# Running the V projection in between the steps of the QK projection, with PSUM banks of its own

## The chip, the cores and the metric

The kernel runs on the eight cores of one Trainium2 chip. Each core does two of the sixteen sequences, with the same program, and no core talks to another. The metric is the device time of the slowest core, in microseconds (us). Names of engines in this text: PE is TensorE, DVE is VectorE, ACT is ScalarE, POOL is GpSimd, SP is SyncE.

## The reference, cut to what matters

One decoder layer: half a SwiGLU, a mixer (dilated attention on 8 heads beside an HGRN2 recurrence on 4 heads), an output projection, half a SwiGLU. The change lies ahead of the attention, where Q, K and V are made from the normalised input `h`:

```python
h = _rms_norm(x, mix_norm[layer])
proj = h @ w_in[layer]
aq, ak, av, hq, hf, hi, hg = jnp.split(proj, split_at, axis=-1)
aq = _partial_rope(_rms_norm(aq.reshape(b, s, ATTN_HEADS, HEAD_DIM), q_norm[layer]), cos, sin)
ak = _partial_rope(_rms_norm(ak.reshape(b, s, ATTN_HEADS, HEAD_DIM), k_norm[layer]), cos, sin)
av = av.reshape(b, s, ATTN_HEADS, HEAD_DIM)
attn_out = _dilated_attention(aq, ak, av)
```

Q and K are normalised per head and partly rotated. V is only projected. The attention has three dilation patterns (1, 4, 16), and the kernel wants V with its tokens gathered in three orders.

## The kernel before, in words

A core does for each of its two sequences: the first SwiGLU in two halves, the attention in two halves of four heads (`attention_half`), the recurrence (`hgrn`), the output projection, and the second SwiGLU. So `attention_half` runs four times. The normalised input lies transposed in SBUF (`hTm`, 2048 tokens by 1024), and the weights come by three DMAs on POOL's queue at the head of `attention_half`, each when the stage before has left their place in the arena.

**What sets the order.** The code calls `p.op` for every instruction; each engine gets its instructions in the order of these calls and runs them strictly in that order. Waits follow from the keys in `reads` and `writes`: an instruction waits for the last writer of what it reads and for the readers of what it overwrites. A PSUM bank has one key, `("ps", bank)`. The argument `dur` and the times that `p.op` adds up serve only a later planner (`interleave` in `hgrn`).

**The QK part.** It runs over 16 tiles of 128 tokens. `qk_mm(tt)` (L468) is 8 matmuls of 512 columns into one bank: 256 columns are Q and 256 are K. `qk_X(tt)` squares that bank on ACT (L478), sums per head on DVE (L480), takes the root on ACT (L482) and the reciprocal on DVE (L484). `qk_Y(tt)` multiplies on DVE by the reciprocal (L494) and the gain (L496), rotates with six small DVE operations (L503 to L509), copies the part that is not rotated on ACT (L511), transposes four 128-column pieces on PE (L514) into bank 6 or 7, and copies them to `qkT` on ACT (L516). The steps are called two tiles ahead for the matmuls and one tile ahead for `qk_X`. The six banks 0 to 5 go round (`rot_full`), and the slots for the intermediate results lie in the place of the third copy of V.

**The V part.** When all of that has been called, DVE sets the columns of ones in the three copies of V (L530), and 48 tiles (3 orders by 16) follow: 8 matmuls of 256 columns each (L547), and a copy out of PSUM, on ACT (L554) and DVE (L556) by turns. The banks 0 to 5 go round here too.

**The attention itself** follows: scores (L610), exponential on ACT (L616), mask on DVE (L623), and the products with V (L634). It reads `qkT` and all three copies of V.

Of the kernel before, what the change touches and what calls it, by code (L numbers as in the profile page):

```python
# [8 lines left out]
F32 = mybir.dt.float32  # L9
BF16 = mybir.dt.bfloat16  # L10
# [175 lines left out]
class Rot:  # L186
# [4 lines left out]
    def next(self):  # L191
        it = self.items[self.i % len(self.items)]
        self.i += 1
        return it


def build(stage=3, dbg=False, nseq=2):
# [21 lines left out]
    with ExitStack() as st:  # L219
# [10 lines left out]
        rt = sb("rt", [128, 1, 4, 64], F32)  # L230
# [5 lines left out]
        def carve(off, shape, dt):  # L236
            n = int(np.prod(shape[1:]))
            nb = n * (4 if dt == F32 else 2)
            assert off % 4 == 0 and off + nb <= ARENA_BYTES, (off, shape)
            a = arena[:, off // 2:(off + nb) // 2]  # L240
            if dt == F32:
                a = a.bitcast(F32)
            if len(shape) == 3:
                a = a.rearrange("p (a b) -> p a b", b=shape[2])
            elif len(shape) == 4:
                a = a.rearrange("p (a b c) -> p a b c", b=shape[2], c=shape[3])
            elif len(shape) == 5:
                a = a.rearrange("p (a b c d) -> p a b c d", b=shape[2], c=shape[3], d=shape[4])
            return a

        hTm = hTb.rearrange("p (k t) -> p k t", t=2048)
# [9 lines left out]
        A0 = 32768  # L261
        xn_m = [carve(A0 + i * 2048, [128, 1024], BF16) for i in range(2)]
        o = A0
        wqk = carve(o, [128, 8, 512], BF16); o += 8192
# [2 lines left out]
        Vaug = []  # L267
        for b in range(3):
            Vaug.append(carve(o, [128, 16, 2, 192], BF16)); o += 12288
        rden = carve(o, [128, 512], F32); o += 2048  # L270
        o += 2048
        pt = [carve(A0 + i * 1024, [128, 512], BF16) for i in range(6)]
        VA2 = A0 + 8192 + 4096 + 16384 + 2 * 12288
        qn2 = [carve(VA2 + i * 2048, [128, 512], F32) for i in range(2)]
        qr2 = [carve(VA2 + 4096 + i * 1024, [128, 512], BF16) for i in range(2)]
        rt2 = [carve(VA2 + 6144 + i * 1024, [128, 4, 64], F32) for i in range(2)]
        qn_a = carve(o, [128, 512], F32); o += 2048
        sq_a = qn_a
        qr_a = carve(o, [128, 512], BF16); o += 1024
        assert o <= ARENA_BYTES, o  # L280
        o = A0
        wi = carve(o, [128, 8, 512], BF16); o += 8192
# [24 lines left out]
        for i in range(4):  # L307
# [12 lines left out]
        p = Prog(nc)  # L320
        PSK = lambda b, h=None: [("ps", b)]
# [5 lines left out]
             reads=["cf"], writes=["lbt0"])  # L327
        p.op("dve", lambda e: e.tensor_tensor(out=lbt[:, 4:8], in0=cf[:, LBL + 4:LBL + 8], in1=cf[:, LBL:LBL + 4], op=ALU.subtract),
             reads=["cf"], writes=["lbt1"])
# [116 lines left out]
        rot_full = Rot([0, 1, 2, 3, 4, 5])  # L446
        rot_half = Rot([(b, 0) for b in range(6)])
        rot_S = Rot([4, 5, 6, 7])
        pti = [0]
        evi = [0]  # L450

        def hslot(bh):
            b, h = bh
            return psf[b][:, h * 256:(h + 1) * 256]

        def attention_half(hf):
# [5 lines left out]
            qbank = {}  # L462

            def qk_mm(tt):
                bk = rot_full.next()
                qbank[tt] = bk
                for kc in range(8):
                    p.op("pe", lambda e, kc=kc: e.matmul(psf[bk][:, :], lhsT=hTm[:, kc, tt * 128:(tt + 1) * 128], rhs=wqk[:, kc, :],  # L468
                                                       start=(kc == 0), stop=(kc == 7)),
                         reads=[("hTm", tt), ("wqk", 0), ("wqk", 1)], writes=PSK(bk))  # L470

            def qk_X(tt):
                bk = qbank[tt]
                sl = tt % 2
                qn_s = qn2[sl]
                qn3 = qn_s.rearrange("p (h d) -> p h d", d=64)
                kqn = ("qn", sl)
                p.op("act", lambda e: e.activation(out=qn_s[:, :], in_=psf[bk][:, :], func=AF.Square, scale=0.125),  # L478
                     reads=PSK(bk), writes=[kqn])
                p.op("dve", lambda e: e.tensor_reduce(out=ss8[:, sl, :], in_=qn3, axis=AX.X, op=ALU.add),  # L480
                     reads=[kqn], writes=[("ss8", sl)])
                p.op("act", lambda e: e.activation(out=rs8[:, sl, :], in_=ss8[:, sl, :], func=AF.Sqrt, bias=EPS, scale=1.0),  # L482
                     reads=[("ss8", sl)], writes=[("rs8", sl)])
                p.op("dve", lambda e: e.reciprocal(out=rs8[:, sl, :], in_=rs8[:, sl, :]), reads=[("rs8", sl)], writes=[("rs8", sl)])  # L484

            def qk_Y(tt):
# [26 lines left out]
                for j in range(4):  # L513
# [2 lines left out]
                p.op("act", lambda e: e.copy(out=qkT[:, :, tt * 128:(tt + 1) * 128], in_=psb[tb][:, 0:4, :]),  # L516
                     reads=[("ps", 6 + tb)], writes=[("qkT", tt)])

            qk_mm(0)
            qk_mm(1)  # L520
            qk_X(0)
            for tt in range(16):
                if tt + 2 < 16:
                    qk_mm(tt + 2)
                if tt + 1 < 16:
                    qk_X(tt + 1)
                qk_Y(tt)
            p.retire(["qn", "qr", "rt"])
            for b in range(3):
                p.op("dve", lambda e, b=b: e.memset(Vaug[b][:, :, :, 64:128], 1.0), writes=[("Va", b, "ones")])  # L530
            for b in range(3):
                Vv = Vaug[b].rearrange("p t a (k d) -> p t a k d", d=64)
                for tile in range(16):
                    if b == 0:
                        tok = lambda kc, tile=tile: hTm[:, kc, tile * 128:(tile + 1) * 128]
                        rk_ = [("hTm", tile)]
                    elif b == 1:
                        rho, j = tile // 4, tile % 4
                        s0 = 512 * j + rho
                        tok = lambda kc, s0=s0: hTm[:, kc, s0:s0 + 509:4]  # L540
                        rk_ = [("hTm", 4 * j + i) for i in range(4)]
                    else:
                        tok = lambda kc, tile=tile: hTm[:, kc, tile:tile + 2033:16]
                        rk_ = allhT
                    bh = rot_half.next()
                    for kc in range(8):
                        p.op("pe", lambda e, kc=kc, bh=bh, tok=tok: e.matmul(hslot(bh), lhsT=tok(kc), rhs=wv[:, kc, :], start=(kc == 0), stop=(kc == 7)),  # L547
                             reads=rk_ + [("wv", 0)], writes=PSK(*bh))
                    src = hslot(bh).rearrange("p (a k d) -> p a k d", a=2, k=2, d=64)
                    dst = Vv[:, tile, :, 0:3:2, :]  # L550
                    eng = "act" if evi[0] % 2 == 0 else "dve"
                    evi[0] += 1
                    if eng == "act":
                        p.op("act", lambda e, src=src, dst=dst: e.copy(out=dst, in_=src), reads=PSK(*bh), writes=[("Va", b, tile)])  # L554
                    else:
                        p.op("dve", lambda e, src=src, dst=dst: e.tensor_copy(out=dst, in_=src), reads=PSK(*bh), writes=[("Va", b, tile)])  # L556
            p.retire(["wqk", "wv", "qn", "qr"])
            allq = [("qkT", tt) for tt in range(16)]
            items = []
# [344 lines left out]
        for seq in range(nseq):  # L904
# [6 lines left out]
            if stage >= 2:  # L911
# [11 lines left out]
                if dbg and seq == 0:  # L923
                    p.op("sp", lambda e: e.dma_start(out=dbg_mixed[:, :, :], in_=mixedT[:, :, :]),
                         reads=[("mixedT", h, b) for h in range(12) for b in range(4)], dma=True)
                wout(ffn_norm=(stage >= 3))
                p.retire(["woA", "woB", "mixedT"])
                if stage == 2:
                    for tt in range(16):
                        p.op("sp", lambda e, tt=tt, seq=seq: e.dma_start(out=out_v[:, seq * 16 + tt, :], in_=resid[:, tt, :]),  # L930
                             reads=[("res", tt)], dma=True)
# [53 lines left out]
def run(inputs, stage=3, dbg=False, cores=NCORES, trace=False):  # L985
    key = (stage, dbg)
    if key not in _NC_CACHE:
        _NC_CACHE[key] = build(stage, dbg)
    nc = _NC_CACHE[key]
    cf, cb = make_consts(inputs)  # L990
    x = np.ascontiguousarray(np.asarray(inputs["x"], np.float32)).reshape(NCORES, TOK, D)
    shared = {
        "cf": cf, "cb": cb,
        "w_in": np.ascontiguousarray(np.asarray(inputs["w_in"], np.float32)[0]),
        "w_out": np.ascontiguousarray(np.asarray(inputs["w_out"], np.float32)[0]),
    }
    for n in ("ffn1_w1", "ffn1_w3", "ffn1_w2", "ffn2_w1", "ffn2_w3", "ffn2_w2"):
        shared[n] = np.ascontiguousarray(np.asarray(inputs[n], np.float32)[0])
    in_maps = [dict(shared, x=x[i]) for i in range(cores)]
    res = run_bass_kernel_spmd(nc, in_maps, core_ids=list(range(cores)), **({"trace": True} if trace else {}))  # L1000
    return res
# [6 lines left out]
```

How the kernel before makes its waits and increments, by code:

```python
        def run(e, eng):  # L148
            waited = {}
            for o in per[e]:
                deps = list(o.deps)
                if o in extra_wait:
                    deps.append(extra_wait[o])
                need = {}
                for d in deps:
                    if d.dma:
                        s, v = d.dsem, d.dval
                    else:
                        s, v = esem[d.eng], d.cnt
                    key = id(s)
                    if waited.get(key, 0) >= v:
                        continue
                    if key not in need or need[key][1] < v:
                        need[key] = (s, v)
                for key, (s, v) in need.items():
                    eng.wait_ge(s, v)
                    waited[key] = v
                ins = o.fn(eng)
                if o.dma:
                    ins.then_inc(o.dsem, 16)
                elif o.flag:
                    ins.then_inc(esem[e], 1)
            last = {}
            for o in per[e]:
                if o.dma:
                    last[id(o.dsem)] = (o.dsem, o.dval)
            for key, (s, v) in last.items():
                if waited.get(key, 0) < v:
                    eng.wait_ge(s, v)
```

## Time and profile before

| what | value |
|---|---|
| median of 4 runs | 4290.71 us (4289.52 to 4321.6) |
| profiled execution, its own time | 4296.1 us |
| span of its slowest core (core 2) | 4294.5 us |
| spans of the eight cores | 4253.6 to 4294.5 us |
| mean granted TensorE clock by core | 0.827 to 0.834 |
| busy share of the span: PE, DVE, ACT, POOL | 77%, 31%, 26%, 5% |
| chain of waits: PE, DVE, DMA, issue, ACT | 66%, 11%, 8%, 7%, 7% |

The profile is one execution, shown for its slowest core. A granted clock of 1.00 is 2.4 GHz and one of 0.50 is 1.2 GHz; a value between them is a stretch with some time at each. PE's matmuls are pipelined and their ends are modelled, so the busy time of a lone group contains the drain of its last matmul.

### The profile page before, as it was taken

To read this page: it belongs to the slowest core of one execution; us is meant where nothing else is said; L and a number is where in the kernel's file an instruction comes from. 1 tells how busy PE (TensorE), PEld (TensorE's weight loads), DVE (VectorE), ACT (ScalarE), POOL (GpSimd) and SP (SyncE) were. 2 spreads that over 40 slices of the span, in tenths; PEclk is the share of its full clock that TensorE was granted. 3 is DMA by queue.
4 is the path that set the end of the run, shared out by engine and by line. 5 is a ranking of instruction groups with operands and counts; after the bars stand their busy time and mean duration, and the time that the engine had idled before them with its cause. 6 is when DMAs were issued, how large, how long until landed. Compare 5 with 4: busy or idle time off the path is not lost.

```text
span 4294.5 us, 48440 instructions; the slowest of 8 cores (4253.6 to 4294.5 us)
## 1 busy us (share of the span) xinstructions
PE 3319.4 (77%) x16752; PEld 1599.4 (37%) x16752; DVE 1344.0 (31%) x2755; ACT 1128.0 (26%) x2154; POOL 208.8 (5%) x238
## 2 busy tenths in 40 slices
PE   7989867848755567989989898577497555689899
PEld 3444325416322223434434343253163222234344
DVE  2121344343234442121221213443432444321211
ACT  2201123423344421111112011234233444212010
POOL 1101000000000001001001010000000000011010
PEclk9999987567576678999999999875775676789999
DMA  9628010010120005639366170100101200066371
GB/s 180 79 40 101 11 15 1 1 15 1 18 25 8 1 10 73 89 77 142 62 131 89 31 104 10 15 1 1 15 1 18 25 8 1 10 89 88 77 102 49
DMA packets 258989, 194.63 MB, mean 45 GB/s; under 512 B 29120, under 2 KB 227904, under 8 KB 258752
## 3 DMA queue, kind: packets, MB, share of 16 engines
q0 software_dynamic: 249504, 157.30, 28.0%
q1 hardware_dynamic: 9248, 34.23, 2.3%
q8 instruction: 141, 2.31, 0.2%
q14 instruction: 96, 0.79, 0.1%
HBM read 332.02 MB, written 16.78 MB: 81 GB/s over the span
## 4 chain that ended last, share of the span: by engine, by line
PE 66%; DVE 11%; DMA 8%; issue 7%; ACT 7%; DVEq 0%; ACTq 0%; POOL 0%; POOLq 0%
PE ps L420 15%; PE ps L397 12%; PE ps L392 12%; DMA hTb<-ffn_w 7%; PE ps L634 5%; PE ps L730 5%; PE ps L547 4%; PE ps L610 4%; PE ps L886 3%; PE ps L674 1%; DVE arena L346 1%; PE ps L351 1%; DMA arena<-w_in 1%; DVE arena L496 1%; DVE arena L494 1%
## 5 line engine op out<-in xcount | busy, mean ns | idle before, releaser
L392 PE MATMUL ps<-hTb 128*128 128x512 bf16 x2816 | 681.1, 386 | 56.0 <-DMA hTb<-ffn_w 56.0
L397 PE MATMUL ps<-hTb 128*128 128x512 bf16 x2816 | 670.2, 381 | 11.3 <-DMA hTb<-ffn_w 11.3
L420 PE MATMUL ps<-arena 128*128 128x512 bf16 x2816 | 635.5, 387 | 0.0
L405 DVE TENSOR_TENSOR arena<-arena,ps 128x512 bf16<-128x512 f32 x352 | 242.1, 688 | 1062.2 <-PE ps L397 1014.0
L403 ACT ACTIVATE arena<-ps 128x512 f32<-128x512 f32 x352 | 210.2, 597 | 1038.0 <-PE ps L392 1009.2
L392 PEld LDWEIGHTS ps<-hTb 128*128 128x128 bf16 x2816 | 277.8, 99 | 399.1 <-issue 78.4
L397 PEld LDWEIGHTS ps<-hTb 128*128 128x128 bf16 x2816 | 276.2, 98 | 352.5 <-issue 26.9
L420 PEld LDWEIGHTS ps<-arena 128*128 128x128 bf16 x2816 | 278.2, 100 | 334.6 <-issue 24.3
L634 PE MATMUL ps<-arena 128*128 128x128 bf16 (+1 forms) x1968 | 256.0, 308 | 84.9 <-DVE arena L623 43.5
L424 DVE SCALAR_TENSOR_TENSOR resid<-ps,resid 128x512 f32<-128x512 f32 x128 | 88.6, 692 | 511.3 <-PE ps L420 511.3
L340 ACT ACTIVATE arena<-resid 128x1024 bf16<-128x1024 f32 x96 | 100.9, 1051 | 544.6 <-PE ps L351 193.9
L616 ACT ACTIVATE arena<-ps 128x512 bf16<-128x512 f32 x320 | 177.5, 572 | 221.0 <-PE ps L610 196.0
L730 PE MATMUL ps<-hTb,arena 128*128 128x512 bf16 x768 | 235.0, 466 | 0.0
L351 PE MATMUL ps<-cb_sb,arena 128*128 128x128 bf16 x768 | 69.9, 244 | 211.9 <-DVE arena L346 202.4
L468 PE MATMUL ps<-arena,hTb 128*128 128x512 bf16 x512 | 184.4, 528 | 59.0 <-DMA arena<-w_in 59.0
L634 PEld LDWEIGHTS ps<-arena 128*128 128x128 bf16 x1968 | 154.3, 136 | 200.3 <-issue 200.2
L805 PE MATMUL ps<-arena 64*128 64x128 bf16 x256 | 62.1, 249 | 201.2 <-DVE arena L797 110.5
L610 PE MATMUL ps<-arena 64*128 64x256 bf16 (+1 forms) x768 | 212.4, 389 | 1.4 <-DVE arena L556 1.4
L547 PE MATMUL ps<-arena,hTb 128*128 128x256 bf16 x1536 | 175.8, 279 | 0.0
L547 PEld LDWEIGHTS ps<-arena,hTb 128*128 128x128 bf16 x1536 | 165.6, 120 | 9.7
L623 DVE TENSOR_TENSOR arena<-arena,cb_sb 128x512 bf16<-128x512 bf16 x240 | 101.7, 425 | 209.7 <-ACT arena L616 207.0
L514 PE MATMUL ps<-cb_sb,arena 128*128 128x128 bf16 x256 | 31.3, 261 | 171.5 <-DVE arena L509 171.5
(103 smaller groups left out, 2698.9 us busy)
## 6 DMA issues: line engine op xcount, KB each, us to landing
hTb<-ffn_w POOLq DMA_DIRECT2D x176, 512.0 KB, 9.2
arena<-ffn_w POOLq DMA_DIRECT2D x16, 2816.0 KB, 25.9
resid<-x SPq DMA_DIRECT2D x16, 1024.0 KB, 22.9
out<-resid SPq DMA_DIRECT2D x32, 512.0 KB, 2.6
arena<-w_in POOLq DMA_DIRECT2D x12, 512.0 KB, 8.3
arena<-w_in POOLq DMA_DIRECT2D x24, 256.0 KB, 7.1
arena<-w_out POOLq DMA_DIRECT2D x4, 1024.0 KB, 8.2
arena<-w_in POOLq DMA_DIRECT2D x2, 1024.0 KB, 8.9
```

What stands on the lines that cost most here:

```text
L392: p.op("pe", lambda e, kc=kc, b1=b1, cc=cc, th=th, slot=slot: e.matmul(psf[b1][:, :], lhsT=w1s[slot][:, kc, cc * 128:(cc + 1) * 128], rhs= ...
L397: p.op("pe", lambda e, kc=kc, b3=b3, cc=cc, th=th, slot=slot: e.matmul(psf[b3][:, :], lhsT=w3s[slot][:, kc, cc * 128:(cc + 1) * 128], rhs= ...
L403: p.op("act", lambda e, b1=b1, si=si: e.activation(out=sg[si][:, :], in_=psf[b1][:, :], func=AF.Silu), reads=PSK(b1), writes=[("sg", si)])
L405: p.op("dve", lambda e, b3=b3, si=si, c=c, th=th: e.tensor_tensor(out=gT[:, c, th * 512:(th + 1) * 512], in0=sg[si][:, :], in1=psf[b3][:, ...
L420: p.op("pe", lambda e, c=c, bk=bk, t=t, dh=dh: e.matmul(psf[bk][:, :], lhsT=gT[:, c, t * 128:(t + 1) * 128], rhs=w2sb[:, c, dh * 512:(dh + ...
L468: p.op("pe", lambda e, kc=kc: e.matmul(psf[bk][:, :], lhsT=hTm[:, kc, tt * 128:(tt + 1) * 128], rhs=wqk[:, kc, :], start=(kc == 0), stop=( ...
L547: p.op("pe", lambda e, kc=kc, bh=bh, tok=tok: e.matmul(hslot(bh), lhsT=tok(kc), rhs=wv[:, kc, :], start=(kc == 0), stop=(kc == 7)), reads= ...
L610: p.op("pe", lambda e, kap=kap, qap=qap, col=col, nq=nq: e.matmul(pS[:, col:col + nq], lhsT=kap, rhs=qap, start=True, stop=True), reads=rk ...
L616: p.op("act", lambda e: e.activation(out=pt[k][:, 0:tot], in_=pS[:, 0:tot], func=AF.Exp, scale=0.125), reads=PSK(sbk), writes=[("pt", k)])
L634: p.op("pe", lambda e, oap=oap, lhs=lhs, a=a, b_=b_, off=off, first=first: e.matmul(oap, lhsT=lhs, rhs=pt[k][:, off + a:off + b_], start=f ...
L730: p.op("pe", lambda e, kc=kc, bk=bk, i=i: e.matmul(psf[bk][:, :], lhsT=wqfg2[wsl][:, kc, i, :], rhs=hTm[:, kc, cols], start=(kc == 0), sto ...
L886: p.op("pe", lambda e, kc=kc, bk=bk, tt=tt, wsb=wsb: e.matmul(psf[bk][:, :], lhsT=mixedT[:, kc, tt * 128:(tt + 1) * 128], rhs=wsb[:, kc, : ...
```

## The change

`attention_half` now calls the QK part and the V part by turns. The QK loop and the V loop become generators, `qk_gen` and `v_gen`. A small loop takes one step of QK (a `qk_mm` of the lead-in, or `qk_mm(tt+2)`, `qk_X(tt+1)`, `qk_Y(tt)` together) and then three tiles of V, until both are through. `qk_mm` uses banks 0 to 2 (`tt % 3`), V uses banks 3 to 5. All copies of V out of PSUM go to ACT. The columns of ones are set before the loop. The two slots of intermediate results move out of the third copy of V, into `qn_a` and `qr_a`, the place of `rden`, an unused stretch behind it and the small tensor `rt`. No instruction is added or taken away.

```diff
         Vaug = []
         for b in range(3):
             Vaug.append(carve(o, [128, 16, 2, 192], BF16)); o += 12288
+        RDEN_OFF = o
         rden = carve(o, [128, 512], F32); o += 2048
+        OLDPT_OFF = o
         o += 2048
         pt = [carve(A0 + i * 1024, [128, 512], BF16) for i in range(6)]
-        VA2 = A0 + 8192 + 4096 + 16384 + 2 * 12288
-        qn2 = [carve(VA2 + i * 2048, [128, 512], F32) for i in range(2)]
-        qr2 = [carve(VA2 + 4096 + i * 1024, [128, 512], BF16) for i in range(2)]
-        rt2 = [carve(VA2 + 6144 + i * 1024, [128, 4, 64], F32) for i in range(2)]
         qn_a = carve(o, [128, 512], F32); o += 2048
-        sq_a = qn_a
         qr_a = carve(o, [128, 512], BF16); o += 1024
+        qn2 = [qn_a, carve(RDEN_OFF, [128, 512], F32)]
+        qr2 = [qr_a, carve(OLDPT_OFF, [128, 512], BF16)]
+        rt2 = [carve(OLDPT_OFF + 1024, [128, 4, 64], F32), rt[:, 0, :, :]]
...
             def qk_mm(tt):
-                bk = rot_full.next()
+                bk = tt % 3
...
-            qk_mm(0)
-            qk_mm(1)
-            qk_X(0)
-            for tt in range(16):
-                if tt + 2 < 16:
-                    qk_mm(tt + 2)
-                if tt + 1 < 16:
-                    qk_X(tt + 1)
-                qk_Y(tt)
-            p.retire(["qn", "qr", "rt"])
+            def qk_gen():
+                qk_mm(0)
+                yield
+                qk_mm(1)
+                yield
+                qk_X(0)
+                yield
+                for tt in range(16):
+                    if tt + 2 < 16:
+                        qk_mm(tt + 2)
+                    if tt + 1 < 16:
+                        qk_X(tt + 1)
+                    qk_Y(tt)
+                    yield
+
             for b in range(3):
                 p.op("dve", lambda e, b=b: e.memset(Vaug[b][:, :, :, 64:128], 1.0), writes=[("Va", b, "ones")])
-            for b in range(3):
+            rot_v = Rot([(3, 0), (4, 0), (5, 0)])
+
+            def v_gen():
+              for b in range(3):
...
-                    bh = rot_half.next()
+                    bh = rot_v.next()
...
-                    eng = "act" if evi[0] % 2 == 0 else "dve"
+                    eng = "act"
...
+                    yield
+
+            gq_, gv_ = qk_gen(), v_gen()
+            alive_q, alive_v = True, True
+            while alive_q or alive_v:
+                if alive_q:
+                    try:
+                        next(gq_)
+                    except StopIteration:
+                        alive_q = False
+                for _ in range(3 if alive_q else 48):
+                    if alive_v:
+                        try:
+                            next(gv_)
+                        except StopIteration:
+                            alive_v = False
+            p.retire(["qn", "qr", "rt"])
```

**PE at the start of `attention_half`.** L468 is the QK matmul, L514 the transposes of one tile, and the matmuls of 256 columns from `hTb` are V. Before:

```order
L468 MATMUL ps<-arena,hTb 128x512 x24
L514 MATMUL ps<-cb_sb,arena 128x128 x4
L468 MATMUL ps<-arena,hTb 128x512 x8
L514 MATMUL ps<-cb_sb,arena 128x128 x4
L468 MATMUL ps<-arena,hTb 128x512 x8
```

Now (V's matmul is L555 in the changed file):

```order
L468 MATMUL ps<-arena,hTb 128x512 x8
L555 MATMUL ps<-arena,hTb 128x256 x24
L468 MATMUL ps<-arena,hTb 128x512 x8
L555 MATMUL ps<-arena,hTb 128x256 x48
L468 MATMUL ps<-arena,hTb 128x512 x8
L514 MATMUL ps<-cb_sb,arena 128x128 x4
L555 MATMUL ps<-arena,hTb 128x256 x24
L468 MATMUL ps<-arena,hTb 128x512 x8
L514 MATMUL ps<-cb_sb,arena 128x128 x4
```

Each group of 24 V matmuls (three tiles) stands behind the transposes of a tile and ahead of the next QK matmuls. Nine V tiles come ahead of the first transposes.

**PE at the end of the projections.** Before, the 384 V matmuls stand between the last transposes and the first scores (L610):

```order
L468 MATMUL ps<-arena,hTb 128x512 x8
L514 MATMUL ps<-cb_sb,arena 128x128 x12
L547 MATMUL ps<-arena,hTb 128x256 x384
L610 MATMUL ps<-arena 128x256 x8
L634 MATMUL ps<-arena 128x128 x4
```

Now (scores are L635):

```order
L514 MATMUL ps<-cb_sb,arena 128x128 x4
L555 MATMUL ps<-arena,hTb 128x256 x24
L468 MATMUL ps<-arena,hTb 128x512 x8
L514 MATMUL ps<-cb_sb,arena 128x128 x12
L635 MATMUL ps<-arena 128x256 x8
```

The last V tiles follow the transposes of tile 12; tiles 13 to 15 have nothing between them, and the scores follow at once.

**ACT in the steps.** Before:

```order
L478 ACTIVATE arena<-ps 128x512
L482 ACTIVATE rs<-ss 128x8
L511 CAST arena<-arena 128x8x48
L516 COPY arena<-ps 128x4x128
L478 ACTIVATE arena<-ps 128x512
```

Now (the copy of a V tile is L562):

```order
L478 ACTIVATE arena<-ps 128x512
L482 ACTIVATE rs<-ss 128x8
L511 CAST arena<-arena 128x8x48
L516 COPY arena<-ps 128x4x128
L562 CAST arena<-ps 128x2x2x64 x3
L478 ACTIVATE arena<-ps 128x512
```

Three copies of V tiles stand ahead of each square.

## Rows read from the trace of the kernel before

**Rows 1.** The page: the chain by line, and the costliest groups (columns as headed).
```profile
## 4 chain that ended last, share of the span: by engine, by line
...
PE ps L420 15%; PE ps L397 12%; PE ps L392 12%; DMA hTb<-ffn_w 7%; PE ps L634 5%; PE ps L730 5%; PE ps L547 4%; PE ps L610 4%; PE ps L886 3%; PE ps L674 1%; DVE arena L346 1%; PE ps L351 1%; DMA arena<-w_in 1%; DVE arena L496 1%; DVE arena L494 1%
## 5 line engine op out<-in xcount | busy, mean ns | idle before, releaser
...
L468 PE MATMUL ps<-arena,hTb 128*128 128x512 bf16 x512 | 184.4, 528 | 59.0 <-DMA arena<-w_in 59.0
...
L547 PE MATMUL ps<-arena,hTb 128*128 128x256 bf16 x1536 | 175.8, 279 | 0.0
```

**Rows 2.** Busy time by stretch: QK and V, then the three later stages.
```profile
core 2: us, PE busy (x) PEld busy (x) DVE busy (x) ACT busy (x) POOL busy (x), PEclk, DMA share, GB/s
590.27:684.43 94.16, 52.12 (x192) 20.22 (x193) 50.33 (x160) 28.39 (x63) 0.00 (x0) 0.70 0.03 5
684.43:728.58 44.15, 44.15 (x386) 41.44 (x385) 14.81 (x26) 9.53 (x25) 0.00 (x0) 0.95 0.01 1
...
877.84:1015.96 138.12, 98.07 (x578) 61.87 (x576) 65.07 (x187) 39.20 (x89) 0.00 (x0) 0.76 0.02 3
2732.52:2869.40 136.88, 92.67 (x576) 60.45 (x576) 65.01 (x186) 38.00 (x88) 0.00 (x0) 0.83 0.02 3
3016.50:3155.30 138.80, 93.60 (x576) 60.94 (x576) 65.08 (x186) 39.16 (x89) 0.00 (x0) 0.81 0.02 3
```

**Rows 3.** Instructions in order of time, all engines, one step of QK.
```profile
start us, us, engine line op out<-in xcount [idle before <-releaser]
...
612.92 0.60 ACT L478 ACTIVATE arena<-ps 128x512 f32<-128x512 f32 x1
613.62 0.69 DVE L480 TENSOR_REDUCE ss<-arena 128x8 f32<-128x512 f32 x1 [1.81 <-ACT arena L478]
...
614.83 0.67 DVE L494 TENSOR_TENSOR arena<-ps,rs 128x512 f32<-128x512 f32 x1
615.61 0.69 DVE L496 TENSOR_TENSOR arena<-arena,cf_sb 128x512 f32<-128x512 f32 x1
...
617.62 0.58 PE L514 MATMUL ps<-cb_sb,arena 128*128 128x128 bf16 x4 [3.56 <-DVE arena L509]
...
618.30 0.59 ACT L516 COPY arena<-ps 128x512 bf16<-128x512 bf16 x1 [1.40 <-PE ps L514]
...
618.78 0.60 ACT L478 ACTIVATE arena<-ps 128x512 f32<-128x512 f32 x1
```

**Rows 4.** Instructions in order of time, PE alone, the first stage.
```profile
600.54 0.58 PE L514 MATMUL ps<-cb_sb,arena 128*128 128x128 bf16 x4 [3.49 <-DVE arena L509]
...
606.41 0.38 PE L514 MATMUL ps<-cb_sb,arena 128*128 128x128 bf16 x4 [2.34 <-DVE arena L509]
...
612.18 1.89 PE L468 MATMUL ps<-arena,hTb 128*128 128x512 bf16 x8
...
634.80 0.58 PE L514 MATMUL ps<-cb_sb,arena 128*128 128x128 bf16 x4 [3.44 <-DVE arena L509]
...
675.58 0.59 PE L514 MATMUL ps<-cb_sb,arena 128*128 128x128 bf16 x4 [1.76 <-DVE arena L509]
681.59 0.58 PE L514 MATMUL ps<-cb_sb,arena 128*128 128x128 bf16 x4 [5.42 <-DVE arena L509]
684.05 0.58 PE L514 MATMUL ps<-cb_sb,arena 128*128 128x128 bf16 x4 [1.88 <-DVE arena L509]
684.43 44.22 PE L547 MATMUL ps<-arena,hTb 128*128 128x256 bf16 x384
```

**Rows 5.** Stretches of 4 us: the granted clock is the third number from the end.
```profile
592.00:596.00 4.00, 4.00 (x17) 1.65 (x16) 0.89 (x2) 1.30 (x3) 0.00 (x0) 0.85 0.05 6
...
684.00:688.00 4.00, 3.95 (x21) 2.91 (x22) 2.36 (x2) 0.96 (x2) 0.00 (x0) 0.50 0.00 0
688.00:692.00 4.00, 4.00 (x35) 3.42 (x33) 3.54 (x4) 0.75 (x2) 0.00 (x0) 0.90 0.00 0
```

**Rows 6.** Instructions in order of time, ACT, then DVE: the ones and the copies of V.
```profile
727.87 0.37 ACT L554 CAST arena<-ps 128x256 bf16<-128x256 f32 x1 [1.37 <-PE ps L547]
...
685.27 1.76 DVE L530 MEMSET arena<- 128x2048 bf16 x1 [1.47 <-PE ps L514]
...
727.01 0.42 DVE L556 CAST arena<-ps 128x256 bf16<-128x256 f32 x1 [1.32 <-PE ps L547]
728.75 0.42 DVE L556 CAST arena<-ps 128x256 bf16<-128x256 f32 x1 [1.32 <-PE ps L547]
```

More of the change, by code:

```diff
@@ L469, in qk_mm @@
                                                        start=(kc == 0), stop=(kc == 7)),
-                         reads=[("hTm", tt), ("wqk", 0), ("wqk", 1)], writes=PSK(bk))
+                         reads=[("hTm", tt), ("wqk", 0), ("wqk", 1)], writes=PSK(bk), dur=0.3)
             def qk_X(tt):
```

## The prediction, made before the changed kernel was run

> **What bounds the kernel now.** I read the page first. Its chain of waits is two thirds PE, mostly the SwiGLU matmuls, which the change leaves alone; the V matmuls have 4% of it, and the small DVE operations of the QK part 1% each [rows 1]. So the question is local: how long does one run of the two projections take, from its first QK matmul to the first scores? The busy time by stretch gives 138.3 us for the first of the four (94.2 of QK, 44.2 of V) and 138.1, 136.9 and 138.8 for the others [rows 2], 552 us together, 13% of the span. In the QK part PE is busy for 52 of 94 us, DVE for 50 and ACT for 28: no engine is full. In the V part PE is full, at a granted clock of 0.95.
>
> The order of time over one step tells why QK is slow. It is one serial ring: the square on ACT, its sum on DVE, root, reciprocal, the two large DVE products, the rotation, and then the transposes on PE. From the start of the square (612.92) to the start of the transposes (617.62) are 4.70 us. The copy on ACT and the next square (618.78) stand behind those transposes: 1.16 us more [rows 3]. From the transposes of tile 0 (600.54) to those of tile 13 (675.58) are 75.0 us, 5.77 a step [rows 4]. The QK matmuls run beside the ring and do not set it.
>
> The clock matters as much. The four transposes take 0.38 us where they start at the high level and 0.58 at the low one; of the 16 groups of the stage shown, 10 are the slow kind. The waits before them differ: the three groups after 3.49, 3.56 and 3.44 us of idle PE all began at the low level [rows 3, 4], and so did some after shorter waits [rows 4]. Then the clock returns only after PE has worked for a while: V's stream begins at 684.43 at 0.50 and the next stretch has 0.90, so it rose near 688.4, after 4.0 us; the first QK matmuls began at 590.27, and a clock of 0.85 in 592 to 596 puts the rise at 593.2, after 2.9 us [rows 2, 4, 5].
>
> **The change, term by term.** The instruction counts stay, so only the order and the waits count.
>
> The new round. The order puts 24 V matmuls behind each group of transposes, and on ACT three copies of V ahead of the next square. The V matmuls do not fill PE's wait for the ring: they stand behind the transposes, so they start when the wait is over, and the next square must let the last V copy go first. So V goes into the ring in series. At the high clock a round is:
> - square to transposes, as now: 4.70 us [rows 3]
> - four transposes of 128 columns at 2.4 GHz: 0.22
> - 24 V matmuls. Two tiles, 16 matmuls, take 1.74 us from one DVE copy to the next (727.01 to 728.75), 0.109 each [rows 6]: 2.62
> - the last V matmul to its copy. The stream's modelled end is 728.65 and its copy starts at 728.75 [rows 4, 6], 0.10; the modelled end has a drain of about 0.16 (a mean of 279 ns for one matmul [rows 1] against a spacing of 109): 0.26
> - the copy to the next square. The copy takes 0.37 [rows 6], and ACT starts its next operation some 0.1 before the end of one (0.59 and a start 0.48 later [rows 3]): 0.27
>
> The sum is 8.07 us. Before, one QK step and three V tiles cost 5.77 + 44.15/16 = 8.53. So even at the full clock the change gains only 0.46 a round: the `qkT` copy that V now covers.
>
> The QK matmuls of a round (8 by 0.213 = 1.71 at the high clock; 1.89 with drain [rows 4]) run beside the ring, right behind V. So PE works 4.55 us together, and then waits 8.07 - 4.55 = 3.5 us for the next transposes. That is the length of wait after which all three groups shown were slow.
>
> The cost of a slow start. If the clock is low when the transposes begin, it stays low for 2.9 to 4.0 us of work [rows 5], all of it now on the ring (transposes and V), and half of that is lost: 1.5 to 2.0, I take 1.75. At 1.2 GHz throughout, a round would be 4.70 + 0.43 + 24 by 0.213 = 5.12 + 0.30 + 0.27 = 10.82.
>
> How many rounds start slow? The trace of before has 10 in 16 with mixed waits, and 3 in 3 with waits of this length. I take three in four, between the two, nearer the first because a working stretch of 4.5 us ahead of the wait is longer than any in the QK part: 0.75 by 1.75 = 1.3 a round, so 9.37.
>
> The stage. Lead-in: 16 QK matmuls and nine V tiles, 3.41 + 7.85 = 11.26 us, 1.75 for the slow start, 0.53 and 4.70 up to the transposes of tile 0: 18.2. Thirteen rounds to those of tile 13: 121.8. Tiles 14 and 15 as now, 681.59 - 675.58 = 6.0 and 2.5 [rows 4], and 0.6 for the last transposes. Together 149.1, against 138.3: +10.8. Four times: +43. The scores then start behind a thin stretch and not behind a dense one; a few matmuls at the low clock, +1 in all.
>
> Edits that I cost at nothing. The three settings of ones (1.76 us each [rows 6]) move to where DVE waits with everybody for the weights (the QK matmuls wait 59 us for them in the four stages, [rows 1]); without that cover they would cost up to 5.3 us a stage. The POOL queue keeps its order. Three banks for QK: `qk_mm(tt+2)` overwrites what `qk_Y(tt-1)` read, which PE has already waited for at the transposes of tt-1. Three banks for V: their copies are over a round earlier. DVE loses its 24 V copies, but it never had a queue behind them. The new slots share no place with anything alive. Bounds for a wait that I overlook here: 0 to 0.1 a step, 0 to +6 us in all.
>
> **The sum.** 4296.1 + 44 = 4340 for an execution like the profiled one, which stood 5.4 us over the median; against the median of 4290.7, 4335 us. A measurement of this kernel can tell about 1% (43 us) from no change, so the forecast lies right at that border.
>
> **Rivals.**
> - The clock holds. If 4.5 us of work in a row keep it up over the wait, the round is 8.07 and the stage 18.2 + 104.9 + 9.1 = 132.2: -6.1, -24 in all, 4266 us, still within 1%. For it: some groups after waits of up to 2.3 us began fast [rows 4]. Against it: none after 3.4 us. With a third of the rounds slow the stage is 139.8, +6 in all, 4297. Chance 0.18 for this and what lies near.
> - Every round starts slow: 13 by 0.45 more than my sum, +5.9 a stage, 4358 us; with 2.0 each and the overlooked wait, 4377. For it: three of three. Chance 0.14. The Trainium skill, "TensorE: Matmul & The Clock Gate", section "HAM oscillation — how this bites in real kernels", describes a loop whose short bursts of matmuls are parted by waits, and in which every burst begins at the low clock again. By that rule this is the outcome, and not the mix; the trace agrees for the three long waits, and not for every step.
> - The clock never comes back: rounds of 10.82, lead-in 27.5, stage 177.3, +39, 4447 us. Against it: a slow round would be 9 us of work in a row, and 4.0 were enough [rows 5]. Chance 0.02.
> - Faster: V really goes under the ring. It decides for itself at the square: were `qk_X` of the next tile free to run before the V copies, the ring would be 5.77 and the three copies (0.8), 6.6 a round, and the stage 18.2 + 85.8 + 9.1 = 113, -25, 4190 us. To gain 1% a round must be below 7.7 us. Against it stands the order on ACT. Chance 0.05.
>
> The forecast's own case (half to all rounds slow, 4318 to 4357) has 0.61. Some six tenths of it is over 4334, so slower is 0.37 + 0.14 + 0.02 = 0.53, faster 0.05, the same 0.42. The range: 4270 leaves out the faster end, and 4375 takes in the case of every round slow.
>
> **What would show it.** In the changed kernel's order of time: from one group of transposes to the next 8.1 us for some rounds and 9.6 to 9.9 for others, nothing between for long; waits of PE of about 3.5 us before each, ended by the DVE rotation; the square on ACT always released by, or right behind, a V copy; transposes of 0.58 in about three of four; a stage of 149 us, with a granted clock near 0.85. DVE's settings of ones lie before the first QK matmul. I am wrong on the order if squares start before the V copies, wrong on the clock if the transposes are mostly 0.38 (then 4266), and wrong on the size of a slow start if the slow rounds are not 1.5 to 2.0 longer than the fast ones. Stages elsewhere should stay within 1 us or so.

## The result and the profile after

| | before | changed |
|---|---|---|
| profiled execution, span of the slowest core | 4294.5 us | 4336.0 us |
| its own time | 4296.1 us | 4337.65 us |
| mean granted clock by core | 0.827 to 0.834 | 0.833 to 0.837 |
| chain of waits: PE, DVE, DMA, issue, ACT | 66, 11, 8, 7, 7% | 67, 11, 8, 7, 7% |

The ratio of changed to before is 1.0103, with a 95% interval of 1.0057 to 1.0150. The forecast was 4335 against 4290.7, which is 1.0103. It had put the border between slower (0.53) and the same (0.42) at 1%, and the interval lies on both sides of it: these runs show that the kernel is slower than before, and not which of the two it was. Runs in which a die of the chip was disturbed are left out of all ratios here, those of the experiments too.

The busy time by stretch, for the four runs of the two projections on the slowest core of the changed kernel:

```profile
core 6: us, PE busy (x) PEld busy (x) DVE busy (x) ACT busy (x) POOL busy (x), PEclk, DMA share, GB/s
586.28:735.87 149.59, 94.60 (x568) 64.62 (x575) 50.22 (x160) 45.93 (x111) 0.00 (x0) 0.84 0.02 2
888.86:1036.47 147.61, 92.66 (x569) 63.60 (x575) 50.37 (x160) 47.12 (x112) 0.00 (x0) 0.85 0.01 2
2751.92:2900.11 148.19, 93.53 (x568) 64.12 (x574) 50.28 (x160) 45.94 (x111) 0.00 (x0) 0.85 0.01 2
3049.84:3200.05 150.21, 94.13 (x568) 64.47 (x575) 50.25 (x160) 47.11 (x112) 0.00 (x0) 0.84 0.01 1
sum 595.60, PE 374.91 PEld 256.82 DVE 201.11 ACT 186.10 POOL 0.00; mean PE 93.73 PEld 64.20 DVE 50.28 ACT 46.53 POOL 0.00
```

They sum to 595.6 us; the four of before made 552.1 [rows 2]. That is +43.5, and the span grew by 41.5. Over all eight cores a stage took 149.5 us on the mean, against 137.9.

The order of time, PE alone, in the first of them. Read the start of each L514, and the length of the V burst (L555) behind it:

```profile
605.68 0.58 PE L514 MATMUL ps<-cb_sb,arena 128*128 128x128 bf16 x4 [3.76 <-DVE arena L509]
606.06 4.09 PE L555 MATMUL ps<-arena,hTb 128*128 128x256 bf16 x24
...
625.23 0.38 PE L514 MATMUL ps<-cb_sb,arena 128*128 128x128 bf16 x4 [3.34 <-DVE arena L509]
625.45 4.45 PE L555 MATMUL ps<-arena,hTb 128*128 128x256 bf16 x24
629.73 1.89 PE L468 MATMUL ps<-arena,hTb 128*128 128x512 bf16 x8
634.96 0.38 PE L514 MATMUL ps<-cb_sb,arena 128*128 128x128 bf16 x4 [3.34 <-DVE arena L509]
635.18 4.45 PE L555 MATMUL ps<-arena,hTb 128*128 128x256 bf16 x24
...
644.70 0.38 PE L514 MATMUL ps<-cb_sb,arena 128*128 128x128 bf16 x4 [3.34 <-DVE arena L509]
644.92 2.78 PE L555 MATMUL ps<-arena,hTb 128*128 128x256 bf16 x24
647.54 1.89 PE L468 MATMUL ps<-arena,hTb 128*128 128x512 bf16 x8
652.77 0.38 PE L514 MATMUL ps<-cb_sb,arena 128*128 128x128 bf16 x4 [3.34 <-DVE arena L509]
```

The round from 644.70 took 8.07 us and its V burst 2.78. The round from 625.23 took 9.73 us and its burst 4.45. Everything else in them is equal, the wait of PE at their end (3.34 us, for the rotation on DVE) included. In this stage 10 of the 13 V bursts are long. Over all cores and stages (416 rounds) the mean round is 9.33 us; 74% are slow ones of 9.78, and the others take 8.08.

The granted clock (third number from the end) in the slow round, and in four bursts of 4 us, the last one a fast one:

```profile
625.00:626.00 1.00, 0.77 (x9) 0.71 (x10) 0.00 (x0) 0.30 (x1) 0.00 (x0) 0.90 0.00 0
626.00:627.00 1.00, 1.00 (x6) 0.72 (x5) 0.00 (x0) 0.29 (x1) 0.00 (x0) 0.50 0.00 0
...
629.00:630.00 1.00, 1.00 (x9) 0.80 (x8) 0.00 (x0) 0.20 (x2) 0.00 (x0) 0.90 0.00 0
630.00:631.00 1.00, 1.00 (x6) 0.44 (x5) 0.04 (x1) 0.86 (x2) 0.00 (x0) 1.00 0.00 0
```

```profile
606.06:610.06 4.00, 4.00 (x27) 3.06 (x26) 0.00 (x0) 1.33 (x3) 0.00 (x0) 0.67 0.00 0
615.85:619.85 4.00, 4.00 (x25) 2.96 (x24) 0.00 (x0) 1.33 (x3) 0.00 (x0) 0.61 0.02 4
625.45:629.45 4.00, 4.00 (x25) 2.97 (x23) 0.00 (x0) 1.33 (x3) 0.00 (x0) 0.57 0.00 0
644.92:648.92 4.00, 4.00 (x34) 3.28 (x32) 0.15 (x1) 2.20 (x5) 0.00 (x0) 1.00 0.02 4
```

The clock fell to 1.2 GHz at about 625.8, 0.6 us after PE had begun to work again, and came back near 629.2, when most of the V burst was over. The transposes themselves still ran fast.

The ring of that round, all engines; it answers to [rows 3]:

```profile
627.11 0.37 ACT L562 CAST arena<-ps 128x256 bf16<-128x256 f32 x1 [0.82 <-PE ps L555]
628.82 0.37 ACT L562 CAST arena<-ps 128x256 bf16<-128x256 f32 x1 [1.33 <-PE ps L555]
...
629.99 0.37 ACT L562 CAST arena<-ps 128x256 bf16<-128x256 f32 x1 [0.80 <-PE ps L555]
630.26 0.60 ACT L478 ACTIVATE arena<-ps 128x512 f32<-128x512 f32 x1
630.96 0.69 DVE L480 TENSOR_REDUCE ss<-arena 128x8 f32<-128x512 f32 x1 [5.99 <-ACT arena L478]
```

The square of the next tile (630.26) stands right behind the last copy of V, 0.27 us after its start, and DVE has been idle for 5.99 us until the sum. From the square to the next transposes (634.96) are 4.70 us, as before.

### The profile page after: what moved, and what is told of

Read it like the earlier page. It is cut to its first block, busy times and chain, and to the rows that moved or that the text cites. A ratio compares the mean times of both kernels' runs of the same rounds, so it can differ in the third digit from the quotient of the medians.

```text
span 4336.0 us, 48022 instructions; the slowest of 8 cores (4301.2 to 4336.0 us)
## 1 busy us (share of the span) xinstructions
PE 3279.3 (76%) x16494; PEld 1609.1 (37%) x16752; DVE 1304.4 (30%) x2659; ACT 1162.2 (27%) x2250; POOL 208.8 (5%) x238
## 4 chain that ended last, share of the span: by engine, by line
PE 67%; DVE 11%; DMA 8%; issue 7%; ACT 7%; DVEq 0%; ACTq 0%; POOL 0%; POOLq 0%
PE ps L420 14%; PE ps L397 12%; PE ps L392 12%; DMA hTb<-ffn_w 6%; PE ps L555 5%; PE ps L659 5%; PE ps L755 5%; PE ps L635 4%; PE ps L911 3%; PE ps L699 1%; DMA arena<-w_in 1%; DVE arena L346 1%; PE ps L351 1%; DVE arena L496 1%; DVE arena L494 1%
## 5 line engine op out<-in xcount | busy, mean ns | idle before, releaser
L420 PE MATMUL ps<-arena 128*128 128x512 bf16 x2758 | 610.8, 381 | 3.4 <-issue 0.4
L555 PE MATMUL ps<-arena,hTb 128*128 128x256 bf16 x1536 | 243.0, 332 | 0.0
L755 PE MATMUL ps<-hTb,arena 128*128 128x512 bf16 x738 | 217.7, 451 | 6.4 <-issue 6.3
L635 PE MATMUL ps<-arena 64*128 64x256 bf16 (+1 forms) x768 | 217.1, 398 | 0.0
L555 PEld LDWEIGHTS ps<-arena,hTb 128*128 128x128 bf16 x1536 | 191.3, 133 | 41.1 <-issue 2.1
L514 PE MATMUL ps<-cb_sb,arena 128*128 128x128 bf16 x256 | 27.3, 235 | 218.7 <-DVE arena L509 218.7
L468 PE MATMUL ps<-arena,hTb 128*128 128x512 bf16 x480 | 120.5, 395 | 70.0 <-DMA arena<-w_in 68.0
```

What stands on the lines that cost most here:

```text
L420: p.op("pe", lambda e, c=c, bk=bk, t=t, dh=dh: e.matmul(psf[bk][:, :], lhsT=gT[:, c, t * 128:(t + 1) * 128], rhs=w2sb[:, c, dh * 512:(dh + ...
L635: p.op("pe", lambda e, kap=kap, qap=qap, col=col, nq=nq: e.matmul(pS[:, col:col + nq], lhsT=kap, rhs=qap, start=True, stop=True), reads=rk ...
L755: p.op("pe", lambda e, kc=kc, bk=bk, i=i: e.matmul(psf[bk][:, :], lhsT=wqfg2[wsl][:, kc, i, :], rhs=hTm[:, kc, cols], start=(kc == 0), sto ...
```

## The experiments

Two theories stand against each other. Mine: V is in series with the ring, through the ACT queue, and PE's clock falls in most rounds. The main rival: something in the parts of the change, or in mixing as such, costs the time. All kernels but `before` and `qk_banks_alone` are made from the changed one. "Stage" is one run of the two projections, the mean of eight cores and four stages; for `late_transposes_alone` no ratio with an interval came out.

| kernel | ratio to before, interval | stage, us |
|---|---|---|
| before | 1 | 137.9 |
| changed | 1.0103 (1.0057 to 1.0150) | 149.5 |
| parts_alone | 0.9956 (0.9921 to 0.9991) | 138.2 |
| copies_by_turns | 1.0032 (1.0005 to 1.0059) | 139.3 |
| copies_on_dve | 0.9929 (0.9894 to 0.9964) | 132.1 |
| qk_twice | 1.0014 (1.0000 to 1.0027) | 137.0 |
| v_before_transposes | 0.9673 (0.9646 to 0.9699) | 101.7 |
| late_transposes_alone | none | 117.7 |
| all_one_step_late | 0.9461 (0.9413 to 0.9509) | 79.4 |
| qk_banks_alone | 1.0020 (0.9983 to 1.0058) | 138.2 |

### The parts without the interleaving

```diff
-                for _ in range(3 if alive_q else 48):
+                for _ in range(0 if alive_q else 48):
```

> The changed kernel with its parts but without the interleaving: three banks for QK and three for V, the new slots, the ones set early, all V copies on ACT, and all 48 V tiles after the last QK step. My theory (V stands in series in the ring, and the clock falls in PE's waits) expects the time of the kernel before: a stage of 137 to 139 us, a ratio of 0.998 to 1.002. The rival that the loss comes from the parts (fewer banks, all copies on ACT) expects much of the 11.5 us a stage here: 1.005 to 1.01.

The stage is that of before, 138.2 us. So three banks for each, the new slots, the early ones and all copies on ACT cost nothing while V runs by itself: the rival falls for the parts taken alone. The ratio is 0.2 to 0.3% under what I expected; with equal stages that lies elsewhere in the program (see `qk_banks_alone`).

### Does the clock make the slow rounds?

```diff
-                for kc in range(8):
+                for kc in [k for _ in range(2) for k in range(8)]:
                     p.op("pe", lambda e, kc=kc: e.matmul(psf[bk][:, :], lhsT=hTm[:, kc, tt * 128:(tt + 1) * 128], rhs=wqk[:, kc, :],
                                                        start=(kc == 0), stop=(kc == 7)),
```

> The changed kernel with every QK tile's eight matmuls issued twice into the same bank (the second eight start the sum anew, so the sums are the same): 128 matmuls of 512 columns more a stage, 27 us of PE work at the high clock, put where PE waits for the ring; its wait falls from 3.3 to about 1.6 us. My theory: the clock then stays high and the rounds are all near 8.1 us; the lead-in gets 3.4 us longer; a stage of 134 to 139 us, 11 to 15 us less than the changed kernel in spite of more work, a ratio to before of 0.99 to 1.002. The rival that the slow rounds come from something else (V's weight loads with a stride, ACT) expects no round faster, a stage of 152 to 155 us and a ratio of 1.013 to 1.016.

PE in the order of time, then the stage by the busy times, both on core 0:

```profile
641.70 0.38 PE L514 MATMUL ps<-cb_sb,arena 128*128 128x128 bf16 x4 [1.61 <-DVE arena L509]
641.92 2.78 PE L555 MATMUL ps<-arena,hTb 128*128 128x256 bf16 x24
644.54 3.62 PE L468 MATMUL ps<-arena,hTb 128*128 128x512 bf16 x16
649.66 0.38 PE L514 MATMUL ps<-cb_sb,arena 128*128 128x128 bf16 x4 [1.50 <-DVE arena L509]
```

```profile
593.30:730.53 137.23, 107.26 (x705) 69.53 (x705) 50.16 (x160) 45.95 (x111) 0.00 (x0) 0.95 0.02 3
```

It came out as my theory expected. The wait of PE is 1.5 to 1.6 us and no longer 3.34, the clock of the stage 0.95 and no longer 0.84, and the round 7.96 us. Only 4% of the rounds are slow, instead of 74%. With 27 us more work for PE at the high clock, each stage is 12.5 us shorter than in the changed kernel. That is the low clock's share of the loss, shown by work that does nothing but keep PE busy, and at least that: the doubled matmuls also lengthen the lead-in, by 3.2 us on the mean. It brings the kernel back to before, and not below it, since the series is still there: 8.07 a round is hardly less than 8.53.

### Which engine copies V

```diff
-                    eng = "act"
+                    eng = "act" if evi[0] % 2 == 0 else "dve"
```

> The changed kernel with the V copies on ACT and DVE by turns again. My theory: the last V tile of a round is copied by DVE in every second round, and then the square is free 0.2 to 0.5 us earlier, so at most 3 us a stage less than the changed kernel, a stage of 146 to 150 us and a ratio to before of 1.006 to 1.012. The rival that ACT is overloaded by the copies expects a stage near 140 us and a ratio of 1.00 to 1.003.

I was wrong by a factor of three: the stage is 10.2 us shorter than the changed kernel's and not at most 3. The stage of 139.3 us and the ratio of 1.0032 are close to what the rival (ACT overloaded) had asked for. That rival falls by other runs all the same: ACT has all the copies in `parts_alone` (138.2 us) and in `v_before_transposes` below (101.7 us) too, and is busy for only 46 of 150 us in the changed kernel. The rows on the slowest core, all engines:

```profile
640.55 0.38 PE L514 MATMUL ps<-cb_sb,arena 128*128 128x128 bf16 x4 [3.14 <-DVE arena L509]
640.77 2.78 PE L555 MATMUL ps<-arena,hTb 128*128 128x256 bf16 x24
...
642.77 0.37 ACT L562 CAST arena<-ps 128x256 bf16<-128x256 f32 x1 [1.16 <-PE ps L555]
643.04 0.60 ACT L478 ACTIVATE arena<-ps 128x512 f32<-128x512 f32 x1
...
643.66 0.42 DVE L564 CAST arena<-ps 128x256 bf16<-128x256 f32 x1 [1.32 <-PE ps L555]
644.00 0.68 DVE L480 TENSOR_REDUCE ss<-arena 128x8 f32<-128x512 f32 x1
...
647.85 0.38 PE L514 MATMUL ps<-cb_sb,arena 128*128 128x128 bf16 x4 [2.57 <-DVE arena L509]
```

Where DVE copies the third tile, ACT's square waits only for the second, and runs beside the last eight V matmuls; the sum on DVE then waits for the third copy alone. That round, from 640.55 to 647.85, takes 7.30 us and not 8.07: 0.77 saved in every second round, and not 0.2 to 0.5. And PE's wait at its end is 2.57 us, and fewer rounds have a long V burst: 54%, not 74%. The second effect I had left out altogether. To test this account:

```diff
-                    eng = "act"
+                    eng = "dve"
```

> The changed kernel with all V copies on DVE. After the run with copies by turns my model of the ring says: the last V copy (0.42 us) then stands ahead of the sum on DVE and no longer ahead of the square on ACT, so a round at the high clock is 0.22 + 2.62 + 0.26 + 0.4 + 4.0 = 7.4 to 7.5 us and not 8.07; rounds in which the clock is low add 1.5 to 1.8, half to two thirds of them: 8.3 to 8.6 on the mean, a stage of 136 to 141 us and a ratio of 0.998 to 1.006. The rival that the gain with copies by turns came from sharing the copies between two engines expects a stage above 143 us and a ratio above 1.006.

```profile
637.00 0.38 PE L514 MATMUL ps<-cb_sb,arena 128*128 128x128 bf16 x4 [2.68 <-DVE arena L509]
637.22 2.78 PE L555 MATMUL ps<-arena,hTb 128*128 128x256 bf16 x24
639.84 1.89 PE L468 MATMUL ps<-arena,hTb 128*128 128x512 bf16 x8
644.41 0.38 PE L514 MATMUL ps<-cb_sb,arena 128*128 128x128 bf16 x4 [2.68 <-DVE arena L509]
```

A fast round is 7.41 us, as worked out (7.4 to 7.5); 37% of the rounds are slow and not the half or two thirds that I had expected, so the stage of 132.1 us is shorter than my range and the ratio is under it. The rival that sharing between two engines had helped falls: all copies on one engine are better still. So one choice in the change, the engine of V's copies, decides its sign. With the copies on ACT it loses 1.0%, with the copies on DVE it gains 0.7%.

### Taking V out of the ring

```diff
+            def qk_T(tt):
+                sl = tt % 2
+                qr_s = qr2[sl]
                 tb = rot_T.next()
...
                     qk_Y(tt)
                     yield
+                    qk_T(tt)
```

`qk_Y` loses its transposes and the `qkT` copy to `qk_T`, which is called after the three V tiles.

> The changed kernel with the three V tiles of a round called ahead of the transposes of the same step, so that they run while the ring is on DVE, and nothing else moved. My theory: V leaves the ring, a round is 5.8 to 6.1 us, PE waits 1.0 to 1.5 us in it and its clock stays high; a stage of 102 to 108 us, 30 to 36 less than before, a ratio of 0.965 to 0.972. The rival that the two projections collide in another way when they are mixed (the clock low whatever the order, DVE or ACT slowed) expects rounds of 8 us or more and a ratio above 0.99.

```profile
626.43 2.78 PE L560 MATMUL ps<-arena,hTb 128*128 128x256 bf16 x24
630.14 0.38 PE L518 MATMUL ps<-cb_sb,arena 128*128 128x128 bf16 x4 [0.93 <-ACT arena L567]
630.36 1.89 PE L468 MATMUL ps<-arena,hTb 128*128 128x512 bf16 x8
632.09 2.78 PE L560 MATMUL ps<-arena,hTb 128*128 128x256 bf16 x24
635.80 0.38 PE L518 MATMUL ps<-cb_sb,arena 128*128 128x128 bf16 x4 [0.93 <-ACT arena L567]
```

```profile
588.24:689.39 101.15, 77.82 (x568) 56.86 (x574) 50.17 (x160) 42.09 (x111) 0.00 (x0) 0.94 0.01 3
```

The round is 5.66 us, which is the QK step of before with V inside it for nothing. Round, wait and stage lie just under what I had expected. PE waits 0.93 us in it and no round of 416 is slow. The rows put that wait down to a V copy (L567), the last semaphore to come; but the last rotation on DVE (L509) starts at 629.66, 0.48 ahead of the transposes, as it does in the changed kernel (634.48 and 634.96), so they still wait for the rotation. The rival that mixing as such is bad falls: the same instructions in another order give a stage of 101.7 us instead of 149.5, and a kernel that takes 3.3% less than before.

### How far it goes

In `all_one_step_late` the step calls, in this order:

```diff
+                if tt + 2 < 16:
+                    qk_mm(tt + 2)
+                if tt + 1 < 16:
+                    qk_X(tt + 1)
+                v_copies()
+                if tt >= 1:
+                    qk_T(tt - 1)
+                v_tiles(3)
+                qk_Y(tt)
```

`v_copies` holds the three copies of the last round's V tiles, `v_tiles(3)` the matmuls of the next three.

> A version with nothing of a round in series: the transposes of tile tt-1 and the V copies of the last round are called in step tt, so that on ACT the order is square, root, three V copies, the qkT copy, and the copy of the unrotated part, and PE has QK, transposes and V with no wait between them. My theory (the order of the ring sets the time, and the clock follows PE's waits) expects rounds set by PE at the high clock, 4.55 to 5.0 us, a granted clock near 1.0, a stage of 80 to 88 us and a ratio to before of 0.945 to 0.955. A rival in which DVE or ACT, busy for 3 to 3.2 us a round, sets the round by its gaps expects 5.5 us or more, a stage of 95 us or more and a ratio above 0.96.

```profile
623.93 0.39 PE L518 MATMUL ps<-cb_sb,arena 128*128 128x128 bf16 x4
624.15 2.78 PE L544 MATMUL ps<-arena,hTb 128*128 128x256 bf16 x24
626.77 1.89 PE L468 MATMUL ps<-arena,hTb 128*128 128x512 bf16 x8
628.50 0.39 PE L518 MATMUL ps<-cb_sb,arena 128*128 128x128 bf16 x4
628.73 0.49 PE L544 MATMUL ps<-arena,hTb 128*128 128x256 bf16 x3
```

```profile
591.59:670.10 78.51, 74.90 (x568) 56.83 (x575) 49.92 (x160) 41.62 (x111) 0.00 (x0) 0.98 0.03 4
```

No row shown of PE has a wait any more. The round is 4.57 us, the 4.55 of PE's own work at the high clock. PE is busy for 74.9 of 78.5 us at a clock of 0.98, so the rival falls that DVE (49.9 us busy) or ACT sets the round. The stage, 79.4 us on the mean, is just under my range of 80 to 88. The kernel is 5.4% faster than before, the best of all here.

To part the two gains, the same steps without V in between, and V behind them:

```diff
             qk_mm(0)
-            v_tiles(3)
             qk_mm(1)
...
-                v_copies()
                 if tt >= 1:
                     qk_T(tt - 1)
-                v_tiles(3)
                 qk_Y(tt)
-            v_copies()
             qk_T(15)
+            for _ in range(48):
+                v_tiles(1)
+                v_copies()
```

> As the version with everything one step late, but with no V tile in between: all 48 come after the last QK step, as before. It tells how much of the gain is from the shorter ring and how much from V beside it. My theory: the ring loses the transposes and the qkT copy, a step takes 3.9 to 4.4 us instead of 5.77; V still costs 43 to 44 us after it; a stage of 111 to 120 us and a ratio of 0.975 to 0.983. The rival that the ring is set by PE or the clock expects steps near 5.7 us and a ratio of 0.995 to 1.0.

```profile
621.44 1.89 PE L468 MATMUL ps<-arena,hTb 128*128 128x512 bf16 x8 [0.51 <-DVE arena L494]
...
625.67 1.89 PE L468 MATMUL ps<-arena,hTb 128*128 128x512 bf16 x8 [1.88 <-DVE arena L494]
```

The stage is 117.7 us, within what I expected, with QK steps of 4.23 us where the clock is high. So the shorter ring alone gives 20 us a stage, and V beside it another 38. The QK matmuls now wait for L494 of the step before: with three banks, that is the last reader of the bank. The timed runs were too few for a ratio with an interval; the profiled span of its slowest core is 4219.7 us, 74.8 under that of before, and four times 20.2 would be 81.

### Does the 0.4% of the parts come from the bank rotation?

```diff
             def qk_mm(tt):
-                bk = rot_full.next()
+                bk = tt % 3
```

> The kernel before with one line changed: the QK tiles go round three banks (tile number modulo 3) and no longer move the rotation of six banks that the recurrence and the output projection use after them. The run with the parts alone was 0.4% faster than before with equal stages, and its second recurrence was 6 us shorter. If the bank rotation does that: a ratio of 0.994 to 0.998, and the second recurrence at 350 us instead of 357. If it is the place of the code, the slots or the early ones: a ratio of 0.999 to 1.001 and a recurrence of 357 us.

The recurrence of the second sequence takes 356 us here, and the ratio's interval holds 1: the bank rotation is not it. That recurrence takes 357 us before, 350 with the parts alone and 351 in the changed kernel, as the mean of all cores. It goes with the clock. On core 3 of `before`, `parts_alone` and the changed kernel the granted clock of that stretch is 0.67, 0.69 and 0.69, and PE is busy in it for 188.4, 181.4 and 182.9 us, while the busy times of DVE (156.6 to 156.7 us) and ACT (171.6 to 171.9 us) are equal.

The changed kernel also gives the QK matmuls `dur=0.3` (the diff above leaves it out), which can move the later planner. But the order of the lines on PE, ACT and DVE in that recurrence, on core 3, is the same in these kernels, so it is not a new order. Why PE spends less time at the low clock there stays open, and so does the rest of the 0.4%: 6 us are 0.15%.

## Why the prediction was right, step by step

- **The ring.** I had 8.07 us for a round at the high clock; measured 8.07 and 8.08. The reading that V stands in series came from the order on ACT, and the run with V ahead of the transposes shows it.
- **The slow rounds.** I had three in four, 1.75 us each: a slow round of 9.82 and a mean of 9.37. Measured 74%, 9.78 and 9.33. The run with the QK matmuls issued twice shows that it is the clock. Its share was a choice between 0.62 and 1 and came out better than its reasons, by luck: the moment at which the clock falls was wrong. I had it low when the transposes begin, and named mostly fast transposes as the sign that I was wrong on the clock. They are fast in 12 of 16 groups of the stage shown, and most rounds are slow all the same, since the clock falls just behind them. The length of the V burst was the sign to name. One reading was off too: 4 us at a mean clock of 0.90 put the rise at 688.8 and not at 688.4 [rows 5], so V's stream had 4.4 us of slow work and not 4.0, and 1.75 was a little low as the middle of its own range. Measured were 1.70.
- **The lead-in** was too short: the transposes of tile 0 came 19.4 us after the start (605.68 - 586.28) and not 18.2. Most of that is the clock: it was 0.50 from 586.28 to 590 and 0.59 from 590 to 592, so it rose near 591.7 and cost 2.7 us and not 1.75. The tail was a little shorter than mine. A stage took 149.5 us on the mean, for 149.1 forecast; it was +11.6 instead of +10.8, since the stage of before is 137.9 on the mean and not 138.3.
- **Work behind the stage.** I had +1 in all for scores that start at a low clock. The four attention halves grew by 5 to 6 us in all beyond their projections, and the recurrence of the second sequence gave 5 to 6 back, which no step of mine had. The stretch ahead of the first QK matmul was 4.5 us shorter on the mean (583.4 for 587.9), a stretch that the change leaves alone and that took 582 to 589 us in all kernels here but `qk_twice`. That the sum came out within 1 us is partly luck.
- **The edits at nothing.** The ones did move under the wait for the weights, 572 to 578 us, before the first QK matmul at 586.28. But "all copies on ACT" I had costed as a part of the ring of 8.07 without asking what the other choice would give: 10.2 us a stage less by turns, 17.4 less on DVE, where the whole change is +11.6. The prediction does not name it as a term.
- **Every round slow**, my second rival, would have given 4358; the run shows 74%. This is the rule of the Trainium skill, "TensorE: Matmul & The Clock Gate", section "HAM oscillation — how this bites in real kernels": in a loop of short bursts parted by waits each burst begins slow. The trace agrees in kind and not for every round: three of the 13 V bursts shown ran at the full clock, behind waits of 3.34, 3.14 and 3.29 us, and others behind 3.34 did not.

## What to carry to other kernels

To put independent work between the steps of a serial chain, look at where it stands in each engine's queue: behind the instruction that waits, it lengthens the chain, and ahead of it, it fills the wait. Write out one round (who waits for whom on each in-order engine, the copies out of PSUM too), and let each engine do in step n what became ready in step n-1. Then count PE's wait in a round: with 4.5 us of work or more beside it, 0.9 us left the clock up in all rounds, 1.6 in nearly all, and 3.3 cost the low clock in three of four. With less work beside it that does not hold: in the kernel before, with some 2 us of work in a step, the clock of the QK part was 0.70, at waits of 1.75 to 3.6 us for all but one of the transposes [rows 2, 4].

## What the runs showed of the hardware

The share of rounds with a fall to the low clock rises with PE's wait. With the same 4.55 us of work in a round it was none at a wait of 0.93 us, 37% at 2.68 (in the fast rounds) and 74% at 3.34; with 1.71 us of work more and a wait of 1.5 to 1.6 it was 4%.

Which rounds are slow depends on the rounds before as well: in the changed kernel none of the 105 fast rounds that have a next one in their stage was followed by a second fast one.

A slow round costs 1.6 to 1.7 us, whatever the wait. In the one shown the clock is low from about 625.8 to 629.2 us, nearly all of it V matmuls, and half of that time is lost. And the fall can come after the wait, when PE is already at work: here 0.6 us into it.
